# Moving 32 dots and eight sum groups of a side job to earlier parts of a fused program

## The edit

`EARLY` goes from 144 to 176: 32 more `u` rows stand ahead of the first tile's `v` rows in the order of the gathers, and 11, 11 and 10 more dots stand in the end of the first feed-forward part. The remaining 80 dots all stand in the second feed-forward part's loop. The second tile's weights (`low`, `tanh`, `weigh`, `turn_weights`, `keep_weights`) go from the front into the second feed-forward part: TensorE turns them ahead of the chunk c = 3 of the second matmul, and sums six groups in the chunks 4 to 6, two in each. Two more groups stand at the very start of the front, where the weights were turned, in place of the two ahead of the query, key and value projections.

```diff
@@ scalar, vector and tensor of the front @@
-        if beside:
-            beside.tanh(e, 1)
...
-        more(Beside.STEPS)
-        if beside:
-            beside.low(e, 1)
...
-        if beside:
-            beside.weigh(e, 1)
         normed(h_tiles, rows1, ss1, rs1, nh, 1, [("mB", c) for c in range(4)] if context else [])
-        if beside:
-            beside.keep_weights(e, 1)
...
-        if beside:
-            beside.turn_weights(e, 1)
+        rows(2)
         mark(0)
...
-        rows(2)
         for n, (c, g) in enumerate(qkv):
@@ class Beside @@
-    EARLY = 144
+    EARLY = 176
@@ scalar of a layer of the first block, last layer @@
+            beside.tanh(e, 1)
@@ vector of a layer of the first block, behind the loop over c @@
         if last:
-            beside.vector(e, 20)
+            beside.low(e, 1)
+            beside.weigh(e, 1)
+            beside.keep_weights(e, 1)
         else:
             beside.vector(e, 7)
             beside.low(e, 0)
             routed(4)
             beside.weigh(e, 0)
             for q in range(5, PH):
-                beside.vector(e, 4)
+                beside.vector(e, 14 if q == PH - 1 else 15)
                 routed(q)
             beside.keep_weights(e, 0)
             beside.mark_vector((l + 1, 0))
             beside.vector(e, 4)
@@ tensor of a layer of the first block, second matmul of the feed-forward part @@
             if c == 6 and not last:
                 beside.turn_weights(e, 0)
+            if c == 3 and last:
+                beside.turn_weights(e, 1)
             for f, t in ...:
...
+                if 4 <= c < 7 and last and (f, t) == (1, 1):
+                    rows(1)
             if c < 7:
                 done.then_inc(ff2_done, 1)
+            if 4 <= c < 7 and last:
+                rows(1)
```

More of the change, by code:

```diff
@@ L482, in vector @@
         own = Tally(dve)
-        def more(steps):
-            if beside:
-                beside.vector(e, steps)
         n_marks = [0]
```

## The computation

```python
def peer_block(hb, w_q, sub_keys, u_tab, v_tab):
    ...
    expert = jnp.take_along_axis(cand_i, pos, axis=-1)
    g = jax.nn.softmax(top_s, axis=-1)
    u = u_tab[expert]
    act = jax.nn.gelu(jnp.einsum('nhkd,nd->nhk', u, hb).astype(jnp.float32))
    w = (g * act).astype(hb.dtype)
    return jnp.einsum('nhk,nhkd->nd', w, v_tab[expert])
...
u = jnp.square(jax.nn.relu(jnp.einsum('bsd,df->bsf', h, w_ff1[l])))
x = x + jnp.einsum('bsf,fd->bsd', u, w_ff2[l])
```

## Where the time went without the edit

| what | value |
|---|---|
| median of 3 runs (lowest to highest) | 3226.4 us (3220.37 to 3230.22) |
| the profiled execution's own time, and its span | 3235.86 us, 3234.1 us |
| busy of the span: TensorE, VectorE, ScalarE, GpSimd | 81%, 56%, 15%, 39% |
| `u` gather (L1910 from the chosen indices) x256: busy, mean on GpSimd | 354.1 us, 1383 ns |
| `u` dot (L1810) x256: busy, mean on VectorE | 304.7 us, 1222 ns |
| `v` gather (L1910 from the turned indices) x256: busy, mean on GpSimd | 251.1 us, 981 ns |
| `v` sums (L1867) x1024 matmuls (64 groups): busy on TensorE | 160.3 us |
| end of TensorE's work in the first and in the second feed-forward part | 816.0 us, 1387.2 us |
| start of the front on VectorE, end of its last dot of a `u` row | 1389.4 us, about 1408.5 us |

### Profiler output for the unedited kernel

How to read it: one execution, slowest core, us unless ns; L and a number is a source line. 1 busy time by engine, 2 the same in 40 slices (tenths; PEclk the granted TensorE clock), 3 DMA queues, 4 the chain that set the end, 5 groups by cost and what they waited for, 6 DMA issues and landing times.

```text
span 3234.1 us, 26712 instructions
## 1 busy us (share of the span) xinstructions
PE 2625.5 (81%) x8974; PEld 1410.9 (44%) x8974; DVE 1817.9 (56%) x4670; ACT 479.9 (15%) x1406; POOL 1275.8 (39%) x1076
## 2 busy tenths in 40 slices
PE   5786797999887799955688888887787788888887
PEld 2354455774433467421345433343334543333332
DVE  1438457687113256522137677777646676677774
ACT  0210111000111100000111111111112211111111
POOL 0000535453435456535534544444400244444442
PEclk8988886999997799978898989999989899999988
DMA  6656766897778669988859999999952499999996
GB/s 267 264 195 238 293 235 217 291 387 279 279 269 302 240 251 405 383 308 318 304 180 394 418 419 419 419 420 420 419 214 78 196 415 419 419 418 421 421 421 291
DMA packets 249196, 1046.82 MB, mean 324 GB/s; under 512 B 20550, under 2 KB 53414, under 8 KB 176868
## 3 DMA queue, kind: packets, MB, share of 16 engines
q0 software_dynamic: 147456, 805.37, 62.7%
q1 hardware_dynamic: 96048, 229.44, 19.2%
q10 hardware_dynamic: 5556, 10.30, 0.9%
HBM read 1041.27 MB, written 3.77 MB: 323 GB/s over the span
## 4 chain that ended last, share of the span: by engine, by line
DMA 24%; PE 20%; DVE 7%; POOL 3%; issue 2%; ACT 1%; SPq 0%; DVEq 0%; POOLq 0%; ACTq 0%
PE psum L1723 11%; PE psum L177 6%; DMA sb_second_work<-in_peer_uv,sb_second_scores 5%; DMA sb_second_ring<-in_peer_uv,sb_second_scores 5%; DMA sb_beside_slots<-in_peer_uv,sb_second_scores 5%; DMA sb_beside_slots<-in_peer_uv,sb_beside_small 3%; DMA sb_second_mod<-in_peer_uv,sb_second_scores 3%; DMA sb_second_aux<-in_peer_uv,sb_second_scores 2%; DMA sb_second_ring<-in_peer_w_q 2%; POOL sb_beside_slots L1910 1%; PE psum L1867 1%; DVE sb_second_scores L1433 1%; DVE sb_second_scores L1430 1%; DMA sb_second_mod<-kept_mod 1%; PE psum L171 1%
## 5 line engine op out<-in xcount | busy, mean ns | idle before, releaser
L1910 POOL DMA_INDIRECT sb_beside_slots<-in_peer_uv,sb_beside_chosen x256 | 354.1, 1383 | 393.1 <-DVE sb_beside_slots L1810 202.6
L1723 PE MATMUL psum<-sb_beside_slots,sb_second_scores 128*128 128x512 f32 x648 | 329.0, 653 | 89.7 <-ACT sb_second_scores L1674 88.0
L1810 DVE SCALAR_TENSOR_TENSOR sb_beside_slots<-sb_beside_slots,sb_beside_H 128x1024 f32<-128x1024 f32 x256 | 304.7, 1222 | 119.3 <-DMA sb_beside_slots<-in_peer_uv,sb_beside_chosen 89.0
L1723 PE MATMUL psum<-sb_second_ring,sb_second_scores 128*128 128x512 f32 x624 | 299.9, 632 | 64.0 <-ACT sb_second_scores L1674 64.0
L1910 POOL DMA_INDIRECT sb_beside_slots<-in_peer_uv,sb_beside_small x256 | 251.1, 981 | 247.9 <-PE psum L1867 173.6
L1501 POOL DMA_INDIRECT sb_beside_slots<-in_peer_uv,sb_second_scores x162 | 192.4, 1188 | 288.2 <-PE psum L1723 237.0
L177 PE MATMUL psum<-sb_f_arena,sb_f_ring 128*128 128x256 f32 (+1 forms) x1344 | 295.6, 382 | 9.0 <-issue 9.0
L177 PEld LDWEIGHTS psum<-sb_f_arena,sb_f_ring 128*128 128x128 f32 (+1 forms) x1344 | 250.4, 187 | 55.0 <-issue 13.5
L1501 POOL DMA_INDIRECT sb_second_ring<-in_peer_uv,sb_second_scores x156 | 197.3, 1265 | 191.1 <-PE psum L1723 174.2
L1867 PE MATMUL psum<-sb_beside_slots,sb_xc 128*32 128x512 f32 x1024 | 160.3, 754 | 126.4 <-DMA sb_beside_slots<-in_peer_uv,sb_beside_small 100.4
L1723 PEld LDWEIGHTS psum<-sb_beside_slots,sb_second_scores 128*128 128x128 f32 x648 | 131.6, 208 | 266.4 <-issue 152.5
(11 more groups left out here) (484 smaller groups left out, 3512.3 us busy)
## 6 DMA issues: line engine op xcount, KB each, us to landing
sb_f_ring<-in_w_ff SPq DMA_DIRECT2D x32, 2048.0 KB
sb_context_ring<-in_ada_w SPq DMA_DIRECT2D x23, 2048.0 KB, 13.1
sb_f_ring<-in_w_in SPq DMA_DIRECT2D x8, 2048.0 KB
sb_second_ring<-in_peer_w_q SPq DMA_DIRECT2D x16, 1024.0 KB, 25.3
sb_second_ring<-in_w_qkv SPq DMA_DIRECT2D x6, 2048.0 KB, 23.8
sb_f_ring<-in_w_in SPq DMA_DIRECT2D x6, 1904.0 KB
sb_context_ring<-in_peer_w_q SPq DMA_DIRECT2D x8, 1024.0 KB, 10.2
sb_f_ring<-in_w_out SPq DMA_DIRECT2D x4, 2048.0 KB
```

What stands on the lines that cost most here:

```text
L1723: done = e.matmul(st.pair(("acc", g))[:, half, :], diag[:, n % (4 * BATCH), :], v_of(n)[:, half * 512:(half + 1) * 512], start=(f == 0 and ...
L1810: e.scalar_tensor_tensor(out=row, in0=row, scalar=1.0, in1=self.H[:, t, :], op0=ALU.mult, op1=ALU.mult, accum_out=self.dots[t][:, s:s + 1] ...
L1910: e.indirect_dma_start(out=self.slots[i % self.SLOTS], out_offset=None, in_=self.table, in_offset=bass.IndirectOffsetOnAxis(ap=at, axis=0) ...
```

## Measured

New time over old: 1.0059, so slower.

The changed kernel took 3249.97 us (median of 4 runs, 3249.45 to 3250.75) against 3225.23 us for the kernel before, measured beside it: a ratio of 1.0059, 95% interval 1.0040 to 1.0078, so 19 us slower (13 to 25). The two medians differ by 24.7 us, near the upper end of that interval. The kernel before itself ran between 3220 and 3240 us over all its runs, and its profiled execution took 3235.86 us; kernels are therefore compared by their ratios to it on the same chip, and a difference of a few us between two traces is weak evidence by itself.

The account below looks back on a forecast made before the run. The prediction took gathers of `v` rows to pace the front, TensorE to limit both feed-forward parts, and VectorE to be full where the dots go. Costs of 42 us less a 40 us gain gave 3228 us, range 3204 to 3254.

Parts of the forecast that it names:

- The late second layer: End of first feed-forward part: 32 added dots take about 50 us, TensorE's first second-layer group near 848 us, costing about 22 us.
- The path that the prediction named: Before the second layer: weights copied near 839 us, then four further dots and the columns, TensorE's first group near 848 us.
- The second feed-forward part: In its second matmul: TensorE waits about 8 us at chunk 3, and six groups add 12 us.
- The front, the step that failed: Front: eight fewer groups of gathers worth up to 55 us, six exposed attention heads about 4 us each; gain taken about 40 us.
- The head start: Start of the front: first group came 35 us after its start; now two groups are ready at once.
- The sum: Whole kernel: 42 us of cost less 40 us of front gain, about no change, 3228 us.
- strongest way to slower: Dots wait longer on gathers, second layer starts 35 us late, front returns only 25 us: about 3255 us.

## Review

### Why the prediction was nearly right on the costs and too hopeful on the front

The forecast was 3228 us, about no change, with a range of 3204 to 3254 us. The measured 3250 us lies near the upper end of the range and is 0.59% slower than before, clear of no change; the prediction gave a loss of over 0.3% a chance of 0.32, the smallest of its three. The main cause is the placing of the 32 `u` rows, gather and dot, in the end of the first feed-forward part: with these rows left out of the changed kernel it took 3225.9 us, a ratio of 0.9993 to the kernel before, and with them moved alone the kernel before became 16 us slower (11 to 20).

- **The late second layer.** The prediction had the first tile's weights copied near 839 us and the first group of the second layer near 848, a cost of 22 us. Measured: 842.9 and 853.5 us, 28.6 us late. Back to back a dot starts every 1.15 us, so 32 are 37 us, and VectorE waited another 15 us for rows, with the DMA share at 0.99 to 1.00. The mechanism was right, and the delay was 6 us larger. That 23.3 us were left at the second matmul of the second feed-forward part, close to the forecast 22, is partly luck: with the 32 rows left out, where nothing was late, this point also came 3.5 us earlier than before, and against that kernel the changed one was 26.8 us late there. What the prediction did not mention is that ScalarE was held too: the routing's last exponential came at 839.5 instead of 785.6 us, and the square of `x` that opens the second layer is issued behind it. The Trainium skill, "TensorE: Matmul & The Clock Gate", section "Architectural detail: the array is 16× 32×32, not 1× 128×128", says that ScalarE and VectorE take their queues strictly in order; the trace agrees, since TensorE ran its last chunk at the same time in both kernels (from 788 us), the square started at 809.2 us before, released by TensorE, and at 840.0 after, right behind the exponential. GpSimd then did the second layer's norm, which needs the square, until 845.9 us, four gathers until 851.3, and the columns until 853.5. The path that the prediction named, four further dots (the last ended at 847.8 us), a gather on the last one's slot and the columns, would by the same rows have ended about 2 us sooner (an estimate).
- **The second feed-forward part.** Forecast: 8 us of waiting and 12 us of groups. Measured: 4.5 us of waiting, 3.0 us in which the matmuls behind it ran slower (mean granted clock 0.88), and six groups of 1.92 us, together 19.0 of the 20.1 us by which the part became longer. With the weights turned one chunk later the wait and the slow piece vanished and the part ended 7.7 us sooner.
- **The front, the step that failed.** The prediction priced the eight groups moved away from the front's gathers at 6.9 us each, up to 55 us, set against it six attention heads at about 4 us each that come out into the open, and took a gain of 40 us; its own two prices give 31, and it doesn't say where the other 9 come from. The front became 24.4 us shorter (286.3 to 261.9 us from the end of the feed-forward part to the experts' first queries). Three stretches make it up. The first projection came 32.8 instead of 44.1 us after the end of the feed-forward part (11.3 us gained). From there to the last group that waited for its rows it took 185.8 instead of 198.3 us (12.5 gained). The tail from there to the queries took 43.4 instead of 43.9 us. So the price of a group was about right, 7.6 us before and 7.7 after, but only two groups left the stretch that waits for rows, 26 before and 24 after. Of the other six of the eight, two stand ahead of the first projection in both kernels, and four stood in the tail of before, where groups of 1.9 us waited for no rows. Seen from the last group of all: it came 58 us sooner after the start of the front, as the 55 us had it, but six heads (about 20 us) and two pieces of the output projection (14 us, on which the prediction put no price) came out into the open behind it. With six groups put back into the front it grew by 17.7 us, 3.0 us a group, and again 26 groups waited for rows, 7.7 us each.
- **The head start.** Two groups did come at once, 5.9 us after the feed-forward part instead of 34.7, but the first projection gained 11.3 us only. It waited 5.1 us for its own weights, and its input was late as well, since GpSimd issued the eight gathers that the early groups released ahead of its step of the norm. With the dots moved alone, where no group comes that early, the first projection started 28.4 us after the feed-forward part, sooner than in the changed kernel. That the eight gathers also slowed the projection's weights, which came in the same stretch at a DMA share of 1.01 (1440 to 1465 us), is likely, but no run shows it.
- **The sum.** Forecast 42 - 40; measured 43.4 - 24.4 = 19.0 us by the two traces up to the experts' first queries, and 19 us (13 to 25) by the timed runs. That the two agree so well is partly chance, since the spans of the traces differ by 14.4 us. The term that was mis-sized is the front's gain, by 16 us. The stated strongest way to slower, 3255 us with a front that returns 25 us, which lies 1 us outside the stated range, is close to what happened, though with the layer 29 and not 35 us late.

So the 32 dots cost what the change lost. Of the 24 us that the front returns, 13 come with the dots moved alone, whose front no longer finishes dots. The moved weights and groups cost 20 us in the second feed-forward part and return the other 11 or 12 by the traces; the timed runs can't tell the changed kernel (ratio 1.0059) from the one with only the dots moved (1.0049).

### What to carry to other kernels

Work that is done "beside" is free only as long as the engine that carries it is done before the next stage asks that engine, or anything queued behind it, for something: VectorE was 95% busy where 32 dots were added, and routing, exponentials and the columns for TensorE all stood behind them. Before pricing the removal of a buffered transfer, count which of them something still waits for: a group cost 7.6 to 7.7 us of gathers where TensorE waited for rows, but of eight groups moved only two left that stretch, and put back into the front six of them cost 3.0 us each. When an early start is the goal, look at what else the new first instruction waits for (here the projection's weights, and a norm that stood behind new gathers in GpSimd's order) before counting the whole head start.

### What was not expected of the hardware

A wait of 4.5 us on TensorE cost 7.5 us: the 48 matmuls of 512 columns behind it took 23.64 instead of 20.68 us, at a mean granted clock of 0.88 over that stretch, and with the wait removed by turning the weights a chunk later 128 such matmuls ran at 0.43 us each throughout. The gathers of 512 KB rows beside the streaming feed-forward weights brought the DMA engines to a share of 0.99 to 1.00 at only 377 to 380 GB/s; in the second feed-forward part such gathers beside the same kind of weights showed 1.03 at 409 to 410 GB/s. Why the end of the first part moves less at the same share is not shown.
